# Transposes of the gated values and of the normalised conv output moved from TensorE to SyncE's DMA queue

### Which function is being tuned?

```python
def parallel_conv_mixer(h, w_mix_in, conv_a_w, conv_b_w, conv_b_b, ln_b_g, ln_b_b, w_mix_out):
    u = h @ w_mix_in                                   # (B, S, 2560)
    b_a, c_a, v_a, glu_v, glu_g = split(u)             # 512 channels each
    y_a = b_a * causal_dwconv(c_a * v_a, conv_a_w)     # width 3
    z = glu_v * sigmoid(glu_g)
    z = causal_dwconv(z, conv_b_w) + conv_b_b          # width 31
    y_b = silu(layernorm(z, ln_b_g, ln_b_b))
    return concat([y_a, y_b]) @ w_mix_out              # 1024 -> 1024
...
x = x + rmsnorm(parallel_conv_mixer(rmsnorm(x, mix_pre_g), ...), mix_post_g)
x = x + rmsnorm(memory_cross_attention(rmsnorm(x, xa_pre_g), mem_n, ...), xa_post_g)   # 4 heads, 256 memory tokens
x = x + rmsnorm(swiglu_ffn(rmsnorm(x, ffn_pre_g), ...), ffn_post_g)                    # hidden 2816
```

### Which lines change?

Both sets of transposes leave TensorE. SyncE's queue issues eight transposing DMAs from `zst` straight into `zp` once all gated values are there, and sixteen from `zc` into `yb`, one after each normalised block. The PSUM evictions of the first set (`zp_ev`) are gone, and silu works in place on `yb` after eight of the second set have landed. Each group of `zp` now begins 16 elements ahead of its 128 values, of which the last two before them hold the halo. `zp` thus grows from 130 to 144 elements a group, and the buffers behind it change places.

```diff
--- before.py
+++ after.py
@@ -27,7 +27,8 @@
 GC = 128 // P
 NG = 512 // GC
 ND = 3
-ZW = HT + TAU
+ZO = 16
+ZW = ZO + TAU
 RMS_EPS = 1e-6
 LN_EPS = 1e-5
 
@@ -106,9 +107,9 @@
         R_CONV = 72 * K
         R_ZST = 120 * K
         R_ZP = 136 * K
-        R_CVX = R_ZP + NG * ZW * 2
-        R_WOUT = R_CVX + 4 * (2 + P) * TAU * 2
-        R_TM = R_WOUT + 16 * K
+        R_WOUT = R_ZP + NG * (HT + TAU) * 2
+        R_CVX = R_WOUT + 16 * K
+        R_TM = R_CVX + 4 * (2 + P) * TAU * 2
         R_HS2 = R_TM + 8 * K
         R_JK = R_HS2 + 2 * K
         R_HS0 = R_JK + 2 * K
@@ -181,7 +182,7 @@
         G3 = buf("G3", [128, D], F32, 28 * K)
         G2 = buf("G2", [128, D], F32, 112 * K)
         h3 = [buf("h3a", [128, 8, FT], BF16, 104 * K), buf("h3b", [128, 8, FT], BF16, R_TM + 4 * K)]
-        actb = buf("actb", [128, NJ, FT], BF16, R_CVX)
+        actb = buf("actb", [128, NJ, FT], BF16, R_WOUT)
         sg = buf("sg", [128, 2, FT], F32, R_ZP + 12 * K)
         jk2 = buf("jk2", [128, D], BF16, R_ZP + 12 * K)
 
@@ -190,7 +191,7 @@
         GU_C = [116 * K]
         GU_D = [48 * K + 4 * K * i for i in range(3)]
         GU_E = [R_ZST + 4 * K * i for i in range(4)]
-        GU_F = [R_CVX + 22 * K + 4 * K * i for i in range(3)]
+        GU_F = [R_WOUT + 22 * K + 4 * K * i for i in range(3)]
         GU_G = [4 * K * i for i in (2, 3, 0, 1)]
         GU_AT = GU_A + GU_B + GU_C + GU_D + GU_E + GU_F + GU_G
         wgu = [buf("wgu%d" % j, [128, 2, 8, 128], BF16, GU_AT[j]) for j in range(NJ)]
@@ -226,22 +227,24 @@
         s_x = [sem("s_x%d" % s) for s in range(11)]
         l_id, l_gr, l_sm, l_sm2, l_sel, l_wsm, l_cb = (sem(n) for n in (
             "l_id", "l_gr", "l_sm", "l_sm2", "l_sel", "l_wsm", "l_cb"))
+        s_zt = [sem("s_zt%d" % k) for k in range(8)]
+        s_nt = [sem("s_nt%d" % h) for h in range(2)]
         l_gm, l_g1, l_g2, l_g3, l_g4 = (sem(n) for n in ("l_gm", "l_g1", "l_g2", "l_g3", "l_g4"))
 
-        p_g0, p_tx, p_glu, p_hs, p_cv, p_zt, p_conv, p_b, p_nt, p_out = (sem(n) for n in (
-            "p_g0", "p_tx", "p_glu", "p_hs", "p_cv", "p_zt", "p_conv", "p_b", "p_nt", "p_out"))
+        p_g0, p_tx, p_glu, p_hs, p_cv, p_conv, p_b, p_out = (sem(n) for n in (
+            "p_g0", "p_tx", "p_glu", "p_hs", "p_cv", "p_conv", "p_b", "p_out"))
         p_kv, p_A, p_B, p_ta, p_sc, p_tp, p_t3, p_gu = (sem(n) for n in (
             "p_kv", "p_A", "p_B", "p_ta", "p_sc", "p_tp", "p_t3", "p_gu"))
 
-        a_g0, a_sqx, a_tx, a_glu, a_cv, a_zt, a_cat, a_yb, a_kv, a_A, a_B = (sem(n) for n in (
-            "a_g0", "a_sqx", "a_tx", "a_glu", "a_cv", "a_zt", "a_cat", "a_yb", "a_kv", "a_A", "a_B"))
+        a_g0, a_sqx, a_tx, a_glu, a_cv, a_cat, a_yb, a_kv, a_A, a_B = (sem(n) for n in (
+            "a_g0", "a_sqx", "a_tx", "a_glu", "a_cv", "a_cat", "a_yb", "a_kv", "a_A", "a_B"))
         a_sqp, a_sqa, a_sqf, a_exp, a_ta, a_t3, a_sg = (sem(n) for n in (
             "a_sqp", "a_sqa", "a_sqf", "a_exp", "a_ta", "a_t3", "a_sg"))
 
         o_e, o_r, o_c, o_ln = (sem(n) for n in ("o_e", "o_r", "o_c", "o_ln"))
 
-        d_c, d_hx, d_tx, d_z, d_zx, d_zh, d_wc, d_cv, d_zt, d_conv, d_cat, d_ya = (sem(n) for n in (
-            "d_c", "d_hx", "d_tx", "d_z", "d_zx", "d_zh", "d_wc", "d_cv", "d_zt", "d_conv", "d_cat", "d_ya"))
+        d_c, d_hx, d_tx, d_z, d_zx, d_zh, d_wc, d_cv, d_conv, d_cat, d_ya = (sem(n) for n in (
+            "d_c", "d_hx", "d_tx", "d_z", "d_zx", "d_zh", "d_wc", "d_cv", "d_conv", "d_cat", "d_ya"))
         d_bn, d_ag, d_lb, d_ln = (sem(n) for n in ("d_bn", "d_ag", "d_lb", "d_ln"))
         d_g2, d_A, d_B, d_t, d_x, d_ha, d_max, d_rec, d_p, d_pT, d_h3, d_a, d_sg = (sem(n) for n in (
             "d_g2", "d_A", "d_B", "d_t", "d_x", "d_ha", "d_max", "d_rec", "d_p", "d_pT", "d_h3", "d_a", "d_sg"))
@@ -304,8 +307,7 @@
         def tx_done(n):
             return (d_tx, TXD[n]) if n in TXD else (a_tx, TXA[n])
 
-        TO = [("x", n) for n in XT[:-2]] + [("z", k) for k in range(8)] + [("x", n) for n in XT[-2:]]
-        TO += [("n", 0, c) for c in range(4)] + [("n", 1, c) for c in range(4)]
+        TO = [("x", n) for n in XT[:-2]] + [("x", n) for n in XT[-2:]]
         TFB = {7: 0, 8: 1, 9: 2, 10: 3}
         for i in range(NB + 3):
             if 2 <= i < NB + 2:
@@ -466,14 +468,9 @@
                     i.then_inc(p_cv, 1)
                 held[p] = ((a_cv, CI[n]), (d_cv, CI[n]))
 
-            def z_t(k):
-                q.wait_ge(d_z, len(ZI))
-                t8(("z", k), lambda gg: zst[:, k * 8 + gg, :, :].rearrange("p s c -> p (s c)"), 128,
-                   (a_zt if k % 2 else d_zt, k // 2 + 1)).then_inc(p_zt, 1)
-
             def conv(k):
                 p = pair(("conv", k))
-                q.wait_ge(a_zt if k % 2 else d_zt, k // 2 + 1)
+                q.wait_ge(s_zt[k], 16)
                 q.wait_ge(d_zh, 1)
                 q.wait_ge(d_wc, 8 * (k // 4 + 1))
                 for gg in range(8):
@@ -481,7 +478,7 @@
                     if gg % 4 == 0:
                         free(p, gg // 4)
                     for d in range(ND):
-                        i = mm(pp[p][:, gg * 128:(gg + 1) * 128], zp[:, g, HT - d:HT - d + TAU],
+                        i = mm(pp[p][:, gg * 128:(gg + 1) * 128], zp[:, g, ZO - d:ZO - d + TAU],
                                wconv[:, g * ND + d, :], d, ND)
                 i.then_inc(p_conv, 1)
                 held[p] = ((d_conv, k + 1), (d_conv, k + 1))
@@ -497,12 +494,6 @@
                         i = mm(pp[p][:, h * 512:(h + 1) * 512], winb[:, c, kc, :], hT[:, kc, t0:t0 + 512], kc, 8)
                 i.then_inc(p_b, 1)
                 held[p] = ((d_ya, u + 1), (d_ya, u + 1))
-
-            def n_t(h, c):
-                def block(r):
-                    q.wait_ge(d_ln, 8 * h + r + 1)
-                    return zc[:, 8 * h + r, c * 128:(c + 1) * 128]
-                t8(("n", h, c), block, 128, (a_yb, 4 * h + c + 1)).then_inc(p_nt, 1)
 
             def kv(v):
                 w, lw = ((wk, l_wk), (wv, l_wv))[v]
@@ -689,12 +680,8 @@
                        rhx[:, :, :, :].rearrange("p (k s) g t -> p k s (g t)", s=P)[:, :, s, :], s, P)
             i.then_inc(p_hs, 1)
             held[p] = ((d_zh, 1), held[p][1])
-            for k in range(2):
-                z_t(k)
             for h in range(1, 4):
                 cv_unit(0, h)
-                z_t(2 * h)
-                z_t(2 * h + 1)
             p = pair("ch")
             free(p, 0)
             for v in range(2):
@@ -717,8 +704,6 @@
                 cv_unit(3, h)
             kv(1)
             for u in range(4):
-                n_t(u // 2, 2 * (u % 2))
-                n_t(u // 2, 2 * (u % 2) + 1)
                 b_unit(u)
             a_mm(0)
             a_mm(1)
@@ -828,12 +813,6 @@
                 q.wait_ge(p_cv, 2 * CI[n] - 1)
                 e.activation(out=ev[:, ev_slot(n), :], in_=pp[PAIR[n]][:, 0:512], func=AF.Copy).then_inc(a_cv, 1)
 
-            def zp_ev(k):
-                q.wait_ge(p_zt, k + 1)
-                q.wait_ge(d_hx, XI[15])
-                e.activation(out=zp[:, k * 8:(k + 1) * 8, HT:ZW], in_=tbv(TBANK[("z", k)]).rearrange(
-                    "p (g t) -> p g t", t=TAU), func=AF.Copy).then_inc(a_zt, 1)
-
             def conv_a(u):
                 c, hf_ = u // 2, u % 2
                 q.wait_ge(o_c, c + 1)
@@ -855,8 +834,9 @@
                     "p (a n) -> p a n", a=4), func=AF.Copy).then_inc(a_kv, 1)
 
             def yb_ev(h, c):
-                q.wait_ge(p_nt, 4 * h + c + 1)
-                e.activation(out=yb[:, c, h * 1024:(h + 1) * 1024], in_=tbv(TBANK[("n", h, c)]), func=AF.Silu,
+                q.wait_ge(s_nt[h], 128)
+                v = yb[:, c, h * 1024:(h + 1) * 1024]
+                e.activation(out=v, in_=v, func=AF.Silu,
                              scale=sm[:, SM_LNG + c:SM_LNG + c + 1],
                              bias=sm[:, SM_LNB + c:SM_LNB + c + 1]).then_inc(a_yb, 1)
 
@@ -998,13 +978,11 @@
                     sqx(b + 3)
                 glu_ev(b, 0, 4)
             cv_ev(0, 0)
-            zp_ev(1)
             for h in range(1, 4):
                 cv_ev(0, h)
                 if h == 1:
                     sqx("m0")
                     sqx("m1")
-                zp_ev(2 * h + 1)
             ev_free("ch")
             q.wait_ge(p_cv, 2 * CI["ch"])
             e.activation(out=ev[:, ev_slot("ch"), 0:8], in_=pp[PAIR["ch"]][:, 0:8], func=AF.Copy).then_inc(a_cv, 1)
@@ -1129,11 +1107,6 @@
                 tt(cvx[:, c, (2 + 4 * h) * TAU:(6 + 4 * h) * TAU], pp[PAIR[n]][:, 512:1024], ev[:, ev_slot(n), :],
                    MUL).then_inc(d_cv, 1)
 
-            def zp_ev(k):
-                q.wait_ge(p_zt, k + 1)
-                e.tensor_copy(out=zp[:, k * 8:(k + 1) * 8, HT:ZW], in_=tbv(TBANK[("z", k)]).rearrange(
-                    "p (g t) -> p g t", t=TAU)).then_inc(d_zt, 1)
-
             def conv_ev(k):
                 q.wait_ge(p_conv, k + 1)
                 q.wait_ge(l_cb, 16)
@@ -1309,11 +1282,9 @@
```

(14 more changed lines are left out.)

### Where does the old version spend its time?

How to read it: one execution, slowest core, us unless ns; L and a number is a source line. 1 busy time by engine, 2 the same in 40 slices (tenths; PEclk the granted TensorE clock), 3 DMA queues, 4 the chain that set the end, 5 groups by cost and what they waited for, 6 DMA issues and landing times.

```text
span 886.0 us, 13561 instructions; the slowest of 8 cores (880.0 to 886.0 us)
## 1 busy us (share of the span) xinstructions
PE 854.5 (96%) x4804; PEld 427.7 (48%) x4804; DVE 392.2 (44%) x567; ACT 305.8 (35%) x639; POOL 126.5 (14%) x262
## 2 busy tenths in 40 slices
PE   4889999999999999999999999999999999999996
PEld 2554565665444444444444444444444444444442
DVE  2448348747667777776522222331323312311222
ACT  3355322263556766554323112331113311211111
POOL 3134002100322322222210000000100000000000
PEclk9999999999999999999999999999999999999998
DMA  8768009976961324217999223100230101300011
GB/s 193 221 142 168 27 13 166 166 133 109 237 152 51 95 62 154 96 49 149 205 200 211 45 95 119 48 24 1 73 143 24 48 1 72 113 8 0 1 47 72
DMA packets 21716, 87.12 MB, mean 98 GB/s; under 512 B 2929, under 2 KB 2929, under 8 KB 20498
## 3 DMA queue, kind: packets, MB, share of 16 engines
q0 software_dynamic: 7488, 36.01, 24.0%
q1 hardware_dynamic: 14162, 50.24, 16.5%
HBM read 103.38 MB, written 16.78 MB: 136 GB/s over the span
## 4 chain that ended last, share of the span: by engine, by line
PE 90%; issue 2%; ACT 2%; DVE 2%; DMA 1%; POOL 1%; POOLq 0%; DVEq 0%; ACTq 0%
PE pp L415 86%; PE pp L425 4%; DMA ident_s<-ident 1%; DVE hs L1088 1%; DVE xc L1088 1%; ACT jk L882 1%; ACT jk L889 0%; ACT jk L912 0%; ACT pbe L932 0%; POOL st L1433 0%; ACT pb L932 0%; DVE tm L1091 0%; DVE hT L1109 0%; ACT jk L799 0%; DVE pT L1238 0%
## 5 line engine op out<-in xcount | busy, mean ns | idle before, releaser
L415 PE MATMUL pp<-h3a,wgu 128*128 128x512 bf16 x704 | 154.2, 379 | 0.0
L415 PE MATMUL pp<-h3b,wgu 128*128 128x512 bf16 x704 | 152.9, 379 | 0.0
L1091 DVE TENSOR_TENSOR actb<-pp,sg 128x512 bf16<-128x512 f32 x83 | 57.3, 691 | 194.2 <-PE pp L415 194.1
L1091 DVE TENSOR_TENSOR tm<-pp,G 128x512 f32<-128x512 f32 x96 | 65.0, 689 | 122.4 <-PE pp L415 110.0
L882 ACT ACTIVATE jk<-pp 128x512 bf16<-128x512 f32 x96 | 57.6, 600 | 165.2 <-PE pp L415 155.0
L415 PE MATMUL pp<-wda,actb 128*128 128x512 bf16 x512 | 113.1, 379 | 0.0
L947 ACT ACTIVATE sg<-pp 128x512 f32<-128x512 f32 x83 | 49.4, 597 | 180.9 <-PE pp L415 180.9
L415 PEld LDWEIGHTS pp<-h3b,wgu 128*128 128x128 bf16 x704 | 68.7, 98 | 82.1
L415 PEld LDWEIGHTS pp<-h3a,wgu 128*128 128x128 bf16 x704 | 68.5, 98 | 80.4
L415 PEld LDWEIGHTS pp<-wda,actb 128*128 128x128 bf16 x512 | 50.1, 98 | 60.4
L1425 POOL TENSOR_SCALAR st<-st 128x1 f32<-128x1 f32 x48 | 19.5, 407 | 360.4 <-ACT jk L882 360.3
(11 more groups left out here) (138 smaller groups left out, 881.8 us busy)
## 6 DMA issues: line engine op xcount, KB each, us to landing
xd<-x SPq DMA_DIRECT2D x28, 512.0 KB, 5.6
wgu<-w_gu POOLq DMA_DIRECT2D x22, 512.0 KB, 16.2
xc<-x SPq DMA_DIRECT2D x16, 512.0 KB, 5.0
x<-xc SPq DMA_DIRECT2D x16, 512.0 KB, 4.0
out<-xd SPq DMA_DIRECT2D x16, 512.0 KB, 2.7
wda<-w_dn POOLq DMA_DIRECT2D x4, 1024.0 KB, 25.1
xa<-x SPq DMA_DIRECT2D x6, 512.0 KB, 10.9
xb<-x SPq DMA_DIRECT2D x6, 512.0 KB, 5.9
```

The lines of the kernel that those rows point to most:

```text
L415: return e.matmul(out, lhsT=lhsT, rhs=rhs, start=k == 0, stop=k == n - 1)
L1091: return e.tensor_tensor(out=out, in0=in0, in1=in1, op=op)
```

### How long did it take before?

| | before |
|---|---|
| time, median of 3 runs | 889.35 us (889.27 to 889.87) |
| time of the profiled execution | 887.51 us |
| its span, slowest core | 886.0 us (cores 880.0 to 886.0) |
| TensorE busy | 854.5 us (96%) |
| VectorE, ScalarE, GpSimd busy | 392.2, 305.8, 126.5 us |
| share of TensorE in the chain that ended last | 90% |
| TensorE busy from 95 to 220 us | 125.0 of 125.0 us, granted clock 1.00 |
| DMA engines busy, 95 to 120 us | 1%, 2 GB/s |
| DMA engines busy, 142 to 183 us | 100%, 167 GB/s |
| first product of `w_out` with `cvx` | 219.7 us |

### What was expected?

TensorE was taken to bound the kernel, without idle time from the first conv-group A unit to the first output projection. Eight pairs at 0.90 us, 7.2 us, leave: 889.35 - 7.2 = 882.2 us, range 880.5 to 893.

### Faster or slower?

The edit cost 1.8% of the run time.

The kernel became slower: 906.18 us (median, 903.49 to 906.69) against 889.61 us in the same comparison, a ratio of 1.018 (95% interval 1.0159 to 1.0201). The profiled execution took 903.49 us with a span of 901.9 us.

A forecast was written before the change was run, and what follows sets the result against it.

The forecast's parts named there:

- The saving on TensorE: First conv-group A unit to first output projection: sixteen transpose groups leave TensorE, 0.90 us a pair, 8 x 0.90 = 7.2 us.
- The first set: Eight transposing DMAs of gated values before the first convolution product: 19 us for the first, about 37 us for all.
- The second set: Normalised conv output's DMAs beside weight loads: 2 MB at 167 GB/s delay the output weight 12.6 us, within 18 us slack.
- The worse case that was named: Second set at 50 GB/s holds the DMA engines 42 us, output weight 24 us past its slack; kernel about 894 us.

### Why was the prediction wrong?

The prediction was 882.2 us with a range up to 893 us and a chance of 0.64 for faster; the kernel took 906.18 us. The step that failed is the cost of the second set of transposes, those of the normalised conv output: it was taken as 12.6 us on the DMA engines, paid by the weight loads, with no wait of ScalarE.

**The main cause.** The second set of transposing DMAs runs beside 6 MB of weight loads on the same 16 DMA engines. These served the two queues one packet in turn, 281 packets each from 158 to 182 us, with 14.5 KB in a packet of the loads and 0.25 KB in one of the transposes. The set therefore hardly moves until the loads are through at 190 us, and its last part is issued at 204 us. ScalarE's silus wait for it. Behind the silus in ScalarE's list stand products of the width-3 convolution, and until they are made VectorE cannot free the PSUM that TensorE's next units need: TensorE stops for 12.09 and 8.09 us. With the weight loads held back until the set had landed, the sixteen transposes took 22 us of issue instead of 53, and the kernel 893.85 us. With the loads where they were and only ScalarE's order altered, the silus behind the products of the convolution, it took 888.7 us. With four later weight loads put behind the post-norm gains as well, it took 882.34 us, 23.8 us less than the change, though the second set was as slow as ever. The Trainium skill, "DMA: Bandwidth & Descriptors", section "Queues, rings and completion order", says that an engine goes round the queues that have work and takes a whole packet from each. The trace agrees, counted in the profile's packets: 281 to 281 here, and 1115 to 1115 when the loads' packets were a quarter as long.

**The saving on TensorE: right.** Sixteen groups of transposes at 0.90 us a pair were to give 7.2 us. With the first four pairs alone replaced the kernel took 3.5 us less, and with all eight pairs replaced and the waits removed 7.6 us less (889.97 to 882.34; by the interval of the ratio 5.4 to 8.6 us).

**The first set: right.** It was to have 19 us for its first transfer and 37 us for all. The DMA engines were nearly idle there before; the eight were issued in 11.05 us and landed about 3 us after issue, and TensorE did not wait.

**The second set: this step failed.** It was sized by its bytes: 2 MB at the 167 GB/s of that stretch, 12.6 us, in which the loads would give way to it. ScalarE was to ask for the first half at 180 us, and no wait was put there. The 180 us was right, the rest was not. The loads did not give way: the output weight took 50.6 us, before it was 50.9 us. The transposes did: from 158 to 182 us they moved 0.07 MB beside 4.08 MB, under 2% of the bytes, so that the first landed after 37.4 us, and ScalarE waited 15.92 us for the first half and 6.54 us for the second. The quantity that mattered was packets. A transpose of 128 KB is some 512 packets of 256 B, so 32 on each engine if they are spread evenly, and each of them waits for a packet of the loads, 98.8% x 24 us x 16 / 281 = 1.35 us. That gives an estimate of 43 us for one transfer; 37.4 us were seen, as the loads ended before it was through. With the loads' packets a quarter as long the same working gives 96.4% x 24 us x 16 / 1115 = 0.33 us a packet and 10.6 us a transfer; the third to fifth issues took 11.6, 11.1 and 9.2 us there, but the first transfer needed 17.5 us to land, so the working is rough.

Two times of this step were read from the kernel before without the shift by the first set: the second set was to start at 157 us and the output weight to be issued at 143.71 us. They were 152.4 and 139.0 us. That decided nothing, as TensorE never waited for this weight in the changed kernel.

**The worse case that was named: another mechanism.** It had transfers so slow that they fill the DMA engines and make the output weight late. Transposes left to themselves are not that slow. With the weight loads held back the sixteen of 128 KB took 1.22 us of issue each (median), moved 91 GB/s and kept the DMA engines 41% busy from 153 to 175 us. The eight of 256 KB, alone on the DMA engines, moved 176 GB/s from 97 to 109 us with the engines 96% busy. The Trainium skill, "Advanced Engine Details and Errata", section "X-Bar Transpose (TRN2)", expects 350 to 400 GB/s of transposing DMAs; no run here came near, and for these sizes the measured rates hold. A late output weight did cost 7.44 us, but only in the run that held the weights back.

**How 16.6 us came about.** In the profiled executions TensorE needs 235.45 - 178.53 = 56.9 us from the end of the products that make the memory values (`kv`) to the first output projection. Before it needed 219.7 - 183.22 = 36.5 us with the second set's 3.6 us in it, so 32.9 us of work. The 24.0 us more are the stops, 12.09 + 8.09 us, 2.7 us in which sixteen products took 6.34 instead of 3.62 us, and 0.8 us on the eight products after the first stop, which took 1.86 us where the eight before it took 1.04 us. The remaining 0.3 us is not accounted for. The windows view of the changed kernel shows why these products were slow (length in us, then the busy time of TensorE, its weight loads, VectorE, ScalarE and GpSimd, then the granted clock, the DMA share and GB/s):

```profile
178.50:192.00 13.50, 13.50 (x65) 6.18 (x64) 2.45 (x2) 1.02 (x1) 0.00 (x0) 1.00 0.93 173
192.00:206.00 14.00, 1.91 (x14) 1.22 (x13) 3.70 (x3) 5.67 (x5) 0.00 (x0) 0.68 0.60 94
206.00:216.00 10.00, 1.91 (x9) 0.87 (x7) 3.71 (x3) 8.02 (x8) 2.23 (x4) 0.50 0.60 108
216.00:222.00 6.00, 6.00 (x20) 2.31 (x18) 3.90 (x4) 2.22 (x3) 0.00 (x0) 0.59 0.96 191
222.00:236.00 14.00, 14.00 (x81) 7.76 (x80) 8.71 (x8) 2.23 (x2) 0.00 (x0) 1.00 0.00 1
```

While TensorE stood still for most of 192 to 216 us the granted clock fell to 0.50, which is 1.2 GHz, and TensorE worked at it for a while after; from 222 us on it was 1.00, 2.4 GHz, again. 24.0 us less the 7.2 us that left the stream is 16.8 us; the measured times differ by 16.6 us.

### What carries over to other kernels?

Before a transfer in small pieces is put where another queue moves large ones, count packets and not bytes: the packets of the small transfer on each DMA engine, times the duration of one packet of the other queue, is an estimate of how long it takes (here 32 x 1.35 = 43 us for 128 KB; with the loads' packets a quarter as long 32 x 0.33 = 10.6 us, where the issues took 9.2 to 11.6 us). Either put it into a stretch where the DMA engines are idle, as the first set was, or see that nothing in any engine's order stands behind it that the bound engine needs soon. And follow what a late landing releases: loads that wait for it go out later and can meet another transfer that has little slack, as the post-norm gains did for 5.2 us.

### What did the runs show of the hardware?

- Two DMA queues with work shared the engines by packets, not by bytes: equal counts at packets of 14.5 KB against 0.25 KB (281 and 281) and of 3.6 KB against 0.25 KB (1115 and 1115).
- A transposing DMA of SyncE's queue can block that queue at its issue: with two ahead of it that had not landed, the third took 31.3 us, and 11.6 us was the longest when the loads' packets were a quarter as long. Without loads beside them an issue took 1.22 us for 128 KB and 1.28 us for 256 KB (medians), so at these two sizes its price hardly depends on the size.
- Alone on the DMA engines, transposes of 256 KB moved 176 GB/s at 96% busy engines, those of 128 KB 91 GB/s at 41%; the weight loads had moved 167 GB/s at 100%. By busy time of the engines transposes were no slower than these loads.
- The small packets took next to nothing from the loads: the output weight took 50.6 us with the transposes under way and 50.9 us without them.
